# One 1 MB transfer for each expert matrix, in place of two of 512 KB

**Trace summary.** The page is one execution under the profiler, slowest core; times in us unless marked ns, Lnnn a source line. Parts: engine busy times, 40 slices in busy tenths (PEclk is TensorE's granted clock), DMA queues, the critical chain, the costliest instruction groups (busy, mean ns, idle before and its releaser), DMA issues.

```text
span 660.9 us, 8113 instructions
## 1 busy us (share of the span) xinstructions
PE 623.4 (94%) x2785; PEld 319.1 (48%) x2785; DVE 350.5 (53%) x698; ACT 164.4 (25%) x413; POOL 89.5 (14%) x77
## 2 busy tenths in 40 slices
PE   4999999999999996899999999999699999999995
PEld 3455444444444443454544554378345554445442
DVE  4206597979997656855413232174796432313215
ACT  6100322333333322212201121142421211212113
POOL 0020000100000104122312221000012112321100
PEclk9999999999999998999999999999889999999999
DMA  9999986898788777799999998582779999999853
GB/s 322 361 362 375 383 278 224 253 376 293 275 300 307 300 291 244 261 402 385 344 353 337 359 329 286 196 328 118 258 268 411 365 335 352 378 371 325 290 173 141
DMA packets 68182, 203.36 MB, mean 308 GB/s; under 512 B 9433, under 2 KB 18765, under 8 KB 68140
## 3 DMA queue, kind: packets, MB, share of 16 engines
q1 hardware_dynamic: 58836, 183.63, 75.0%
q0 software_dynamic: 8656, 18.49, 11.3%
q10 hardware_dynamic: 648, 0.71, 0.4%
HBM read 189.90 MB, written 22.59 MB: 322 GB/s over the span
## 4 chain that ended last, share of the span: by engine, by line
PE 84%; DVE 6%; DMA 5%; ACT 2%; issue 2%; POOL 0%; ACTq 0%; DVEq 0%; POOLq 0%
PE ps L1934 20%; PE psY L1752 12%; PE psY L1970 10%; PE ps L1923 7%; PE psY L1812 4%; PE psY L1965 3%; PE psA L1908 3%; PE psY L1654 2%; PE psA L1654 2%; PE psA L1812 2%; DMA xhat_dram<-xu 2%; DVE acc L990 2%; DMA work<-xhat_dram,work 2%; PE ps L2020 1%; PE ps L1627 1%
## 5 line engine op out<-in xcount | busy, mean ns | idle before, releaser
L1934 PE MATMUL ps<-ring,work 128*128 128x512 f32 x288 | 129.0, 599 | 0.0
L990 DVE SCALAR_TENSOR_TENSOR acc<-adaw,cond,acc 128x1024 f32<-128x1024 f32 x70 | 89.9, 1284 | 9.6 <-DMA adaw<-in_w_ada_dram 7.7
L1934 PEld LDWEIGHTS ps<-ring,work 128*128 128x128 f32 x288 | 54.5, 192 | 66.4 <-issue 66.4
L1752 PE MATMUL psY<-xu,ring 128*128 128x512 f32 x192 | 85.3, 598 | 0.0
L1448 DVE TENSOR_TENSOR work<-work,ps 128x256 f32<-128x256 f32 (+1 forms) x32 | 11.9, 371 | 128.2 <-ACT work L893 106.1
L893 ACT ACTIVATE work<-ps 128x256 f32<-128x256 f32 (+1 forms) x32 | 11.0, 344 | 233.3 <-PE ps L1934 165.0
L1970 PE MATMUL psY<-ring,work 128*128 128x512 f32 x144 | 64.8, 592 | 0.0
L1752 PEld LDWEIGHTS psY<-xu,ring 128*128 128x128 f32 x192 | 35.6, 190 | 43.6 <-issue 43.4
L652 POOL DMA_INDIRECT h_dram<-work x20 | 33.1, 1656 | 154.5 <-DVE work L1481 91.5
L1481 DVE SCALAR_TENSOR_TENSOR work<-psY,work,gbc 128x512 f32<-128x512 f32 x40 | 28.2, 746 | 33.3 <-PE psY L1970 33.3
L886 ACT ACTIVATE work<-psA,modc,scl 128x128 f32<-128x128 f32 x96 | 36.1, 456 | 36.4 <-PE psA L1908 36.4
(11 more groups left out here) (279 smaller groups left out, 755.5 us busy)
## 6 DMA issues: line engine op xcount, KB each, us to landing
adaw<-in_w_ada_dram SPq DMA_DIRECT2D x84, 512.0 KB, 5.2
ring<-in_w_gate_dram SPq DMA_DIRECT2D x48, 512.0 KB, 8.3
ring<-in_w_up_dram SPq DMA_DIRECT2D x48, 512.0 KB, 16.3
ring<-in_w_down_dram SPq DMA_DIRECT2D x48, 512.0 KB, 11.6
xu<-in_w_gate_dram SPq DMA_DIRECT2D x16, 512.0 KB, 9.2
xu<-in_w_up_dram SPq DMA_DIRECT2D x16, 512.0 KB, 16.6
xu<-in_w_down_dram SPq DMA_DIRECT2D x16, 512.0 KB, 14.0
work<-in_w_ada_dram SPq DMA_DIRECT2D x12, 512.0 KB, 9.9
```

What stands on the lines that cost most here:

```text
L990: dve.scalar_tensor_tensor(total, adaw[:, n % ABUF, :], cond[:, k:k + 1], total if k else brow[:, :], ALU.mult, ALU.add).then_inc(mac_step, 1)
L1752: ins = pe.matmul(bank, wt, uT[:, k, :], start=(k == 0), stop=(k == KD - 1))
L1934: ins = pe.matmul(gu_ps[j % 2][:, :].rearrange("p (a f) -> p a f", a=2), xgT[:, col_buf(e), k, :], w_gu(j % 4)[:, :, k, :], start=(k == 0) ...
```

**Starting point.**

- time, median of 3 runs: 662.55 us (661.88 to 662.73)
- the profiled execution's own time: 662.91 us
- its span, first to last instruction: 660.9 us
- TensorE busy: 623.4 us, 94%
- VectorE / ScalarE / GpSimd busy: 350.5 / 164.4 / 89.5 us
- mean granted TensorE clock: 0.987
- moved by DMA: 203.36 MB, mean 308 GB/s
- chain that ended last: PE 84%, DVE 6%, DMA 5%
- expert weights: 192 issues of 512 KB

**Reference program.**

```python
def grouped_moe(h, w_router, b_router, w_gate, w_up, w_down):
    ...
    gates = jnp.sum(jax.nn.one_hot(idx, N_EXPERTS, dtype=jnp.float32) * wts[..., None], axis=1)
    out = jnp.zeros((b * s, d), jnp.float32)
    for e in range(N_EXPERTS):
        hid = jax.nn.silu(t @ w_gate[e]) * (t @ w_up[e])
        out = out + gates[:, e:e + 1] * (hid @ w_down[e]).astype(jnp.float32)
    return out.reshape(b, s, d).astype(h.dtype)

def reference(...):
    ...
    for layer in range(DEPTH):
        ...
        h = h + g1 * mix
        u = rms_norm(h, norm_ffn[layer]) * (1 + sc2) + sh2
        h = h + g2 * grouped_moe(u, w_router, b_router, w_gate[layer], w_up[layer], w_down[layer])
    return rms_norm(h, norm_final)
```

**Modification.** Each of the three matrices of an expert is loaded by one DMA of [128 partitions x 8 KB], where it was loaded by two of [128 x 4 KB] (the first and the second half of every partition's stretch). The same bytes go to the same places in the same order. The semaphores then count 16 a matrix instead of 32, and TensorE's two waits are changed to fit.

```diff
@@ load_expert, on SyncE
                 for name, at0, rows, landed in (("g", 0, gate, gu_in), ("u", 2 * half, up, gu_in),
                                                 ("d", 4 * half, down, dn_in)):
                     if name in parts:
-                        for a in range(2):
-                            sp.dma_start(flat[:, at0 + a * half:at0 + (a + 1) * half],
-                                         rows[:, a * half:(a + 1) * half]).then_inc(landed[j], 16)
+                        sp.dma_start(flat[:, at0:at0 + 2 * half], rows).then_inc(landed[j], 16)
@@ first_product, on TensorE
-                    pe.wait_ge(gu_in[j % 4], 64 * (l * (E // 4) + i + 1))
+                    pe.wait_ge(gu_in[j % 4], 32 * (l * (E // 4) + i + 1))
@@ body, on TensorE
-                    pe.wait_ge(dn_in[j], 32 * (l * (E // 4) + i + 1))
+                    pe.wait_ge(dn_in[j], 16 * (l * (E // 4) + i + 1))
```

**Outcome.** New time over old: 1.0047, so close to no change.

| | before | after |
|---|---|---|
| time, median | 662.64 us (661.88 to 663.04, 4 runs) | 666.69 us (664.44 to 667.76, 4 runs) |
| ratio of after to before | | 1.0047, 95% interval 1.0032 to 1.0062 |
| time and span of the profiled execution | 662.91, 660.9 us | 664.44, 662.4 us |
| gather from issue to landing, median | 9.4 us | 11.6 us |
| scatter (L652, after: L650) from issue to landing, median | 9.2 us | 10.4 us |

The changed kernel is 0.5% slower: 4.1 us by the medians, 3.1 us by the ratio. The ratios given here are not quotients of the two medians, and the two can differ by a microsecond. The profiled execution is the fastest of its four, so it shows less of the loss than the median has.

The account below looks back on a forecast made before the run. The prediction took TensorE to set the pace in the expert loop, with late gathers delaying it. It summed 662.55 + 4 (two gathers) + 1 (scatter chain) to about 667 us, range 662 to 676.

Parts of the forecast that it names:

- TensorE sets the pace and has no use for earlier weights: Expert loop: TensorE busy 137.71 of 140 us, never waiting for weights; removing 96 transfer issues from SyncE is off the path.
- the rows become packets of 8 KB: Weight loads: a partition's contiguous run of 8 KB instead of 4 KB isn't cut, so gather and scatter rows wait longer.
- expert 2's gather, which landed just as TensorE wanted it, would cost 2.3 us in layer 0: Layer 0: gather issued at 274.86 lands at 283.76 us, exactly when TensorE starts its turn; any delay counts, estimated 2.3 us.
- half of the backlog's 4.6 us: Gathers beside weight loads: backlog costs some 4.6 us over the fastest gather's 4.3; doubled packets were assumed to add 2.3 us.
- the same gather in layer 1 would cost 1.2 to 2.2 us: Expert 2's gather in layer 1: 9.5 us from issue to use against median landing of 9.4, costing 1.2 to 2.2 us.
- the scatters behind each other would add a microsecond or so: Each scatter waits for the one before and gathers queue behind them; where that chain lags, a microsecond or so more.
- The other side: DMA engines share by bytes or long packets run more efficiently: 661.5 to 662.5 us; chances: faster 0.13, the same 0.29.
- the forecast's own sum, 662.55 + 4 + 1: Whole kernel: 662.55 us, plus 4 for expert 2's two gathers, plus 1 for the scatter chain, given as about 667.

**Why the prediction was right, and where a part of it was not.**

**The cause.** The kernel went from 662.64 to 666.69 us because an 8 KB stretch of a partition, once loaded as one row, travels as one packet twice as long, and the indirect gathers and scatters of GpSimd, which share the 16 DMA engines with the weights, then take longer to land. One number pair shows it: with the weights in the same single 1 MB transfers, but in rows of 4 KB, the kernel took 661.69 us, and with rows of 8 KB beside it 666.78. The number and size of the transfers make no difference that was measured (0.9991 of the time before, interval 0.9976 to 1.0007). The gathers landed in 8.6 us (median) beside rows of 2 KB, 9.4 and 9.1 beside 4 KB, 11.6 and 11.4 beside 8 KB. Nor is it that more bytes stood ahead of a gather: with the same six transfers out before it, expert 2's gather in layer 0 landed after 10.7 us beside 8 KB rows and 7.9 us beside 4 KB rows. How the engines divide their time is inferred from these landings. The Trainium skill, "DMA: Bandwidth & Descriptors", section "Queues, rings and completion order", says that each DMA engine goes round the queues packet by packet, a packet being several descriptors; by that rule a queue with longer descriptors takes more time a turn, and the landings here agree in direction. (The skill's packet is several descriptors; a packet of the profile, as counted here, is one row.) How many rows go in one turn, no run here shows.

**That TensorE sets the pace and has no use for earlier weights: right.** In the expert loops before and after it waits for gathered rows and for no weights. So sparing SyncE half of its issues bought nothing.

**That the rows become packets of 8 KB: right.** 13,824 packets went, which is 96 x (128 + 16). The prediction drew it from the rows of 4.6 KB of another tensor, which weren't cut in the trace before.

**That expert 2's gather, which landed just as TensorE wanted it, would cost 2.3 us in layer 0: the right wait, somewhat too large.** TensorE waited 0.17 us for it before, 0.94 us in one profile after and 2.02 us in another, a loss of 0.8 and 1.9 us. The estimate that doubled packets add half of the backlog's 4.6 us, 2.3 us, fits the median landing (9.4 to 11.6, 2.2 us), but this gather itself went from 8.9 to 9.6 and 10.7 us, 0.7 and 1.8 us more.

**That the same gather in layer 1 would cost 1.2 to 2.2 us: too much.** TensorE waited 0.28 and 0.41 us there. The forecast put the median landing, 9.4 us, against the 9.5 us from issue to use; this gather itself took 8.3 us before, with about 1 us to spare, and 9.0 and 9.1 us after. It grew by 0.7 to 0.8 us and not by 2.3. Why it grew less than the median was not tried.

**That the scatters behind each other would add a microsecond or so: too little; the runs show this as the larger part.** A scatter waits for the one before it, and gathers are issued behind the scatters. With scatters at 10.4 us instead of 9.2, GpSimd falls back until expert 14's gather is issued 8 us later. Two profiles of runs on the same chip, 8 KB rows against 4 KB rows in equal transfers, account for the loss by the times at which TensorE reaches the same work:

| 8 KB rows less 4 KB rows, us | behind by | added |
|---|---|---|
| turn of expert 2, layer 0 (285.68 - 283.70) | 1.98 | 1.98 |
| turn of expert 14, layer 0 (408.25 - 404.52) | 3.73 | 1.75 |
| last rows, layer 0 (427.95 - 423.87) | 4.08 | 0.35 |
| turn of expert 2, layer 1 (503.98 - 499.86) | 4.12 | 0.04 |
| turn of expert 14, layer 1 (625.80 - 620.69) | 5.11 | 0.99 |
| end (664.3 - 659.2) | 5.1 | 0.0 |

In this pair the gather of expert 2 gives 2.0 us and the chain up to expert 14 and the last rows 3.1 us. A row of the table is good to some 0.3 us (a turn that doesn't wait begins its weight loads that much before its matmuls), and another pair can differ: in the first profile after the change, which ran only 1.5 us longer than the one before, expert 14 of layer 1 was not waited for at all.

Undoing one part at a time agrees on which is larger, and not on the size of the smaller: with 4 KB rows given back to experts 2 to 5 alone the kernel still took 2.0 us more than before (664.58 against 662.58; ratio 1.0044, interval 1.0027 to 1.0062), and with 4 KB rows given back to all others only 0.8 us more (ratio 1.0007, interval 0.9995 to 1.0018), which is not clear of zero.

The 667 us that were forecast are 0.3 us from the median. That is partly luck: terms too large (expert 2's gather, in layer 1 above all) and one too small (the chain) made up for each other, and the forecast's own sum, 662.55 + 4 + 1, is 667.55.

**The other side, an equal share by bytes or more efficient long packets, with gathers as early or earlier: refuted.** The gathers landed later. Long rows did bring the weights sooner (up matrices in 14.0 us, 20.4 with 4 KB rows), but nobody waited for the weights.

**What to carry to other kernels.**

Look at what else is in flight on the DMA engines before merging transfers: a stream that nobody waits for can, by longer rows, delay a small gather that the compute engine waits for. Ask for each latency-bound transfer how much time lies between its issue and its use, and whether a chain of waits multiplies its delay, as the ordered scatters do here. If fewer issues are wanted without that, keep the rows short inside one large transfer (here by 16 free bytes in SBUF between them), but not so short that issues or the engines' time run out, as with each matrix in four transfers of 2 KB rows, which took 1.0168 of the time before.

**What the runs showed of the hardware.**

Cutting the weight transfers into halves of 64 partitions made the kernel take 810.64 us (795.74 to 813.1). Queue 1, the weights', moved 214 GB/s with the engines busy throughout, and a weight transfer took a median of 33.8 us to land, 11.1 before. The Trainium skill, "SBUF — State Buffer", section "Door 1: The DMA port swizzle (why [64,N] ≈ [32,N])", says that the bandwidth goes by how many of 16 ports the partitions reach, and by its table partitions 0 to 63 reach eight. Half of the 436 GB/s that it gives is an estimate of 218 GB/s. The 214 measured for the weights are near it; all queues together moved 251 GB/s in that stretch. That the ports are the reason was not tried.

SyncE's issue of a weight transfer took at least 332 ns for 128 rows whatever their length (2, 4 or 8 KB), 542 ns for 128 partitions of two rows, and 468 ns for 64 partitions.
